# Bias tiles and router weights loaded ahead of their use, and the fourth scatter product in bank 6

## The edit

Three things are changed. GpSimd loads all eight bias tiles and masks them before the attention begins; in the 16 turns it then loads the next tile as soon as a turn has used one, and masks it one step later. The router's weights and bias are loaded after the last Gram level, ahead of the attention, into other places of the expert arena; the place of `logT` moves with them. The fourth scatter product goes to bank 6, which is free once ScalarE has read the transposed hidden values (`hT`), in place of bank 0. The unread products while VectorE picks are 5 in place of 3 in layer 0 and 6 in place of 5 in layer 1.

```diff
-SCAT_BANKS = (0, 1, 7, 0)
+SCAT_BANKS = (0, 1, 7, 6)
...
-        wr = area(33, [KC, 32], M)
-        brt = area(34, [16], M)
-        logT = area(34.25, [T], M)
+        wr = area(36, [KC, 32], M)
+        brt = area(37, [16], M)
+        logT = area(33, [T], M)
...
                 if l == 0:
                     pe.wait_ge(mod_rows, 6)
                     spread(N_EARLY)
-                    keep_clock(7, 3)
+                    keep_clock(7, 5)
                 else:
-                    keep_clock(7, 5)
+                    keep_clock(7, 6)
...
-            def scatter(sems, n, buf):
+            def scatter(sems, n, buf, taken_T):
...
                     if i == 3:
-                        pe.wait_ge(sems["sc_add"], n * 4 + 1)
+                        pe.wait_ge(sems["hT"], taken_T)
...
-                        scatter(s, n - 1, (n - 1) % 2)
+                        scatter(s, n - 1, (n - 1) % 2, n + 1)
...
-            pool.wait_ge(gram, len(LEVELS))
-            for i in range(4):
-                load_bias(i)
-            for i in range(BH * NT):
+            def mask_bias(i):
                 pool.wait_ge(b_dma[i % N_BIAS], 32 * (i // N_BIAS + 1))
                 Gp.tensor_tensor(bias[i % N_BIAS], bias[i % N_BIAS], cst[:, C_COLM:C_COLM + T],
                                  ALU.add).then_inc(b_ready, 1)
-                if i == 2:
-                    for tt in range(NT):
-                        power(ro_ready, tt + 1, rstdo[:, tt * H:(tt + 1) * H], ssq[:, tt * H:(tt + 1) * H], ro_rstd)
-                if i + 4 < BH * NT:
-                    if i + 4 >= N_BIAS:
-                        pool.wait_ge(sc_max, i + 5 - N_BIAS)
-                    load_bias(i + 4)
+
+            def readout_power(tt):
+                power(ro_ready, tt + 1, rstdo[:, tt * H:(tt + 1) * H], ssq[:, tt * H:(tt + 1) * H], ro_rstd)
+
+            pool.wait_ge(gram, len(LEVELS))
+            for i in range(N_BIAS):
+                load_bias(i)
+            for i in range(N_BIAS):
+                mask_bias(i)
+            pool.wait_ge(gram, NLEV)
+            for twice in range(2):
+                pool.dma_start(wr[:, :, 16 * twice:16 * twice + 16],
+                               w_router.rearrange("(p k) e -> p k e", p=P)).then_inc(s_rt, 16)
+            pool.dma_start(brt, b_router.rearrange("(a e) -> a e", a=1).to_broadcast([P, 16])).then_inc(s_rt, 16)
+            readout_power(0)
+            for i in range(N_BIAS, BH * NT):
+                pool.wait_ge(sc_max, i + 1 - N_BIAS)
+                load_bias(i)
+                if i == N_BIAS + 1:
+                    readout_power(1)
+                if i > N_BIAS:
+                    mask_bias(i - 1)
+            mask_bias(BH * NT - 1)
...
             pool.wait_ge(gain_done, 3)
             for n in range(3):
                 load_columns(n)
-            pool.wait_ge(y_done, 2 * NT)
-            for twice in range(2):
-                pool.dma_start(wr[:, :, 16 * twice:16 * twice + 16],
-                               w_router.rearrange("(p k) e -> p k e", p=P)).then_inc(s_rt, 16)
-            pool.dma_start(brt, b_router.rearrange("(a e) -> a e", a=1).to_broadcast([P, 16])).then_inc(s_rt, 16)
```

More of the change, by code:

```diff
@@ L947, in experts @@
                         pe.wait_ge(s["PT"], n + 1)
-                        scatter(s, n - 1, (n - 1) % 2)
+                        scatter(s, n - 1, (n - 1) % 2, n + 1)
                     down(s, n, landed_pair(n, "d"))
                 pe.wait_ge(s["sc_add"], 4 * (end - 1))
-                scatter(s, end - 1, (end - 1) % 2)
+                scatter(s, end - 1, (end - 1) % 2, end)
                 return go
@@ L968, in overflow_pair @@
                 down(s, n, weights("d"))
-                scatter(s, n, 0)
+                scatter(s, n, 0, n + 1)
             def moe(l):
```

## What the kernel has to compute

```python
# neighbourhood_attention: 8 heads, a learnt bias, keys in a window of columns
s_win = einsum('bqhd,bqkhd->bhqk', q_blk, k_win) * scale + bias
s_ctx = einsum('bqhd,bchd->bhqc', q_blk, k_ctx) * scale
p = softmax(concatenate([s_win, s_ctx], axis=-1))

# grouped_moe, once per layer
s = sigmoid(u @ w_router)
sb = s + b_router
# best group of 4 experts, then top 2 in it; gates from s
for e in range(N_EXPERTS):
    h = silu(u @ w_gate[e]) * (u @ w_up[e])
    y = y + gates[..., e:e + 1] * (h @ w_down[e])
```

## Baseline

| | before |
|---|---|
| time, median of 3 (us) | 895.33 (895.09 to 896.81) |
| the profiled execution's own time (us) | 896.22 |
| its span (us) | 894.3 |
| mean granted TensorE clock | 0.968 |
| PE busy | 813.6 us, 91% |
| DVE / ACT / POOL busy | 334.6 / 204.5 / 62.2 us |
| chain of waits: DMA of the router's bias | 1% of the span |
| the output projection's end, first expert weights asked for | 342.7 us |
| transfers' share of time in 400 to 558 us, rate | 9 tenths or more in every slice, 427 GB/s |
| the last up weights of layer 0 asked for | 550.86 us |
| the products that use them start | 579.70 us |

### Its profile

The page is one execution under the profiler, slowest core; times in us unless marked ns, Lnnn a source line. Parts: engine busy times, 40 slices in busy tenths (PEclk is TensorE's granted clock), DMA queues, the critical chain, the costliest instruction groups (busy, mean ns, idle before and its releaser), DMA issues.

```text
span 894.3 us, 10136 instructions
## 1 busy us (share of the span) xinstructions
PE 813.6 (91%) x4245; PEld 443.6 (50%) x4245; DVE 334.6 (37%) x643; ACT 204.5 (23%) x392; POOL 62.2 (7%) x89
## 2 busy tenths in 40 slices
PE   2699999999997898899999999976899999999992
PEld 0477777567565673545344443434454444444431
DVE  2354228488217734413233222334612323133223
ACT  3124216133115633211111111101311111111111
POOL 3100000000407302100000000000000000000000
PEclk9899999999997999699999999999999999999996
DMA  9977755626949227999999999999239999999941
GB/s 353 413 291 299 290 214 196 264 84 227 284 129 205 16 95 279 428 432 425 427 429 425 430 424 429 427 416 409 101 150 424 428 427 428 427 427 428 427 194 71
DMA packets 35281, 283.30 MB, mean 317 GB/s; under 512 B 3310, under 2 KB 4390, under 8 KB 16800
## 3 DMA queue, kind: packets, MB, share of 16 engines
q1 hardware_dynamic: 32896, 277.88, 75.3%
q0 software_dynamic: 2112, 4.16, 4.0%
q10 hardware_dynamic: 224, 0.57, 0.2%
HBM read 281.53 MB, written 1.05 MB: 316 GB/s over the span
## 4 chain that ended last, share of the span: by engine, by line
PE 77%; DVE 11%; DMA 5%; ACT 3%; issue 3%; POOL 1%; DVEq 0%; ACTq 0%; SPq 0%
PE bank L883 25%; PE bank L907 13%; PE bank L872 7%; PE bank L647 3%; PE bank L644 3%; PE bank L619 3%; PE bank L620 3%; PE bank L621 3%; PE bank L561 3%; DMA sb_ring<-in_w_mod 3%; DVE sb_moe_arena L1600 2%; PE bank L920 1%; DMA sb_moe_arena<-in_b_router 1%; DVE sb_mixer_arena L1417 1%; PE bank L733 1%
## 5 line engine op out<-in xcount | busy, mean ns | idle before, releaser
L883 PE MATMUL bank<-sb_ring_b,sb_moe_arena 128*64 128x512 f32 x512 | 141.3, 594 | 0.0
L883 PE MATMUL bank<-sb_ring,sb_moe_arena 128*64 128x512 f32 x512 | 141.2, 594 | 0.0
L883 PEld LDWEIGHTS bank<-sb_ring,sb_moe_arena 128*64 128x64 f32 x512 | 44.7, 137 | 67.8 <-issue 67.7
L883 PEld LDWEIGHTS bank<-sb_ring_b,sb_moe_arena 128*64 128x64 f32 x512 | 44.5, 137 | 67.4 <-issue 67.0
L907 PE MATMUL bank<-sb_ring,sb_moe_arena 128*64 128x512 f32 x256 | 70.8, 595 | 1.6 <-ACT sb_moe_arena L1243 1.6
L907 PE MATMUL bank<-sb_ring_b,sb_moe_arena 128*64 128x512 f32 x256 | 70.8, 595 | 0.0
L872 PEld LDWEIGHTS bank<-sb_moe_arena 128*128 128x128 f32 x512 | 62.9, 204 | 15.6 <-issue 15.6
L872 PE MATMUL bank<-sb_moe_arena 128*128 128x128 f32 x512 | 65.9, 291 | 4.1 <-DVE sb_moe_arena L1678 4.1
L561 PE MATMUL bank<-sb_ring,sb_small 128*32 128x512 f32 x384 | 48.8, 634 | 14.3 <-DMA sb_ring<-in_w_mod 14.2
L1204 ACT ACTIVATE sb_moe_arena<-bank,sb_mod2T 128x128 f32<-128x128 f32 (+1 forms) x72 | 27.9, 468 | 143.8 <-PE bank L872 138.4
L1689 DVE TENSOR_TENSOR sb_moe_arena<-sb_moe_arena,bank 128x512 f32<-128x512 f32 x16 | 16.8, 1052 | 114.1 <-PE bank L883 114.1
(11 more groups left out here) (232 smaller groups left out, 1004.9 us busy)
## 6 DMA issues: line engine op xcount, KB each, us to landing
sb_ring<-in_w_mod SPq DMA_DIRECT2D x24, 2048.0 KB, 12.6
sb_ring_b<-in_w_gate SPq DMA_DIRECT2D x16, 2048.0 KB, 16.0
sb_ring_b<-in_w_up SPq DMA_DIRECT2D x16, 2048.0 KB, 18.8
sb_ring<-in_w_down SPq DMA_DIRECT2D x16, 2048.0 KB, 22.9
sb_ring<-in_w_gate SPq DMA_DIRECT2D x16, 2048.0 KB, 17.5
sb_ring_b<-in_w_down SPq DMA_DIRECT2D x16, 2048.0 KB, 19.5
sb_ring<-in_w_up SPq DMA_DIRECT2D x16, 2048.0 KB, 19.7
sb_ring<-in_w_in SPq DMA_DIRECT2D x8, 2048.0 KB, 17.4
```

Of the source, the lines that this page charges most:

```text
L883: last = mm(bank[64 * e:64 * e + 64, :], xT[:, k, 64 * e:64 * e + 64], w[e][:, k * F:(k + 1) * F], start=k == 0, stop=k == KC - 1, tile_po ...
```

## Forecast, written ahead of the run

Three places, each with another limit: VectorE's bias wait, TensorE's routing pause and clock, the scatter's fourth product; weight transfers cap layer 0. Sum 1.2 + 6 + 3.9 = 11.1 us, from 895.3 to 884.3 us, range 880.5 to 890.

## Timing with the edit

The edit saved 0.79% of the run time.

| | before | changed |
|---|---|---|
| median (us) | 896.60 (895.09 to 898.44, 8 runs) | 889.06 (886.44 to 892.55, 8 runs) |
| ratio, 95% interval | | 0.9921 (0.9898 to 0.9944) |
| the profiled execution's own time (us) | 896.22 | 889.55 |
| its span (us) | 894.3 | 887.8 |
| mean granted TensorE clock | 0.968 | 0.973 |

The change makes the kernel 0.8% faster, some 7 us. Lines of the page of the changed kernel, which answer to those of before: busy time, the chain of waits by line, and the two groups of gate and up products with the idle time ahead of them.

A forecast was written before the change was run, and what follows sets the result against it.

The forecast's parts named there:

- The attention's wait for a bias tile: In the attention, VectorE's one wait for a masked bias tile, 1.16 us, goes; 1.2 us is carried to the end.
- The routing: At layer 0's routing, about 3.7 us off the picking of experts, with full clock about 7 us together.
- The picture that the second routing keeps its clock: Second routing, pauses under a microsecond, keeps clock 1.00 until picking ends; the first, after its pause, averages 0.53.
- The gather at full clock: Layer 0's gather at 369.54 us would take 3.8 us in place of 6.76, without the pause before it.
- The scatter: Fourth scatter product of each pair starts sooner: fourteen times 0.38 us is 5.3 us, half in each layer.
- That layer 0 can't take its whole gain: Layer 0 gets 6 us of its 7 + 2.7, as transfers are busy throughout and weights land hardly earlier.
- 3.7 us to spare: Layer 0's last up weights, asked for at 550.86 us, land 25.1 us later, 3.7 us before their products.
- Layer 1: Layer 1 gains 2.7 us from the scatter and 1.2 us of its gather from one more unread product.
- The feared way to the other side: At the routing the clock falls anyway, layer 0 waits for weights with clock down: about 897.5 us; slower had chance 0.02.

## Afterwards

### Why the prediction was right in its outcome and off in its parts

The prediction was 884.3 us, from 880.5 to 890; the measured median of 889.06 us lies near its upper end. The forecast started from 895.33 us, the median of three runs (less 11.1 us that is 884.2); eight runs of the kernel before give 896.60. Of the forecast gain of 11.1 us about 7.5 came.

The main cause of the outcome: the change frees TensorE and VectorE in four places, some 15 us in all, but in layer 0 the expert weights arrive at a fixed rate, and about half of it is waited for there.

A pair of experts needs 12.58 MB, which take 29.5 us at the measured 427 GB/s, while TensorE with the change needs 27.67 us for a pair where its weights are there; in the changed kernel the last pairs of layer 0 follow each other every 29.36 us. That this is the cause is shown by a cut of the bytes. With half of each down weight tile of layer 0 left unloaded, the changed kernel took 880.93 us in place of 889.06, and the kernel before, cut in the same way, 896.28 in place of 896.6; the cut changed kernel has its pairs 27.67 us apart. So the change is worth 15.4 us without this limit and 7.5 with it.

What survives is what lies ahead of the first request for weights (attention) and in layer 1, and only 3.4 us of what lies between: the last up products of layer 0 start 236.9 us after the first request in the kernel before, and 233.6, 233.6 and 233.8 us in the three kernels that load the router's weights early and all bytes, whether bank 6 is used or not. Of these 3.4 us some 1.0 was time to spare. The other 2.4 us are weights that land earlier behind their first request, chiefly since the router's small loads no longer pass among them: in the 8 us from 4 us behind the first request the transfers moved 340 GB/s before and 432 after, which makes 0.74 MB, by estimate 1.7 us of the stream.

- The attention's wait for a bias tile, put at 1.2 us: the mechanism was right, the size too small. With the bias tiles ahead alone, the stretch from the last Gram level to the first weights was 98.1 us in place of 100.4, and the time's ratio 0.9966 (0.9950 to 0.9981). The one wait that the trace names is 1.16 us; but in the changed kernel the add of the fourth tile came 1.47 us behind the third in place of 3.27, the sixth and the tenth came 0.85 and 0.70 us nearer to the ones before them, and smaller shifts both ways make it 2.6 us from the first add to the last. What sets those steps is not shown. The reloads of bias tiles stand in the chain now and hold up the 13th add by 0.3 us.
- The routing, from the first request for weights to the first gate products, put at 7 us: it came to 7.7 us. Where TensorE had stood for 3.46 us it stands for 0.63, and from 356 to 361 us the granted clock is 1.00 in place of 0.50. The pause and the number of unread products were changed together in every run, so which of them keeps the clock isn't told apart; the clock was 1.00 ahead of the first unread product already. The picture that the second routing keeps its clock because its pauses are under a microsecond was read wrongly: it has one of 1.55 us, ahead of the products that follow the unread ones.
- The gather at full clock, a part of those 7 us: it took 3.81 us in the changed kernel, but 5.44 in the profiles with the router's loads alone and with the fourth scatter product put back in bank 0. The first gate products came as early there (26.0 us after the first request, against 25.8), since another wait ended last, told below.
- The scatter, put at 0.38 us for each pair: 0.50 us. Pairs of layer 1 follow each other every 27.67 us in place of 28.17. The estimate counted the gap ahead of the fourth product and not the slower step behind it, of 0.34 us where the others have 0.23.
- That layer 0 can't take its whole gain, since the transfers are busy throughout: right, and the most useful step. Its working is the step that failed. I gave layer 0 6 us: 3.7 us to spare, since the last up weights were read as landing 25.1 us behind their request, and the rest for asking earlier. The 25.1 us was the median of two transfers, and the products wait for both; the second takes 27.4 us, so the spare time was 1.0 us. With the scatter change alone, which frees only half a microsecond a pair, the last up products waited 2.04 us and layer 0 gained 0.5 us up to them. The changed kernel gained 3.4 us there, 2.4 us of it from the stream as told above and not from asking earlier. Behind it the clock took and gave: the products behind the last wait took 8.78 us in place of 7.09, at a granted clock of 0.81, and the first pooling products of layer 1 took 5.57 us in place of 7.25. From the first request to layer 1's first gather the profiles have 306.1 us before, 302.2 in the changed kernel, 300.4 with the fourth product back in bank 0 and 300.6 with the router's loads alone. So gains of 3.9, 5.8 and 5.5 us stand beside the 6 us, but not for its reasons: where that number came near, it was luck. The faster pooling products are in the kernel before with fewer bytes too, so they aren't put down to the change.
- Layer 1, put at 3.9 us: 3.6 us by the trace, all of it scatter; its first gather still took 5.34 us against 5.42, so the 1.2 us expected of one more unread product did not come. TensorE still stands 1.46 us ahead of that gather. The sum came near because this term was too large by 1.1 us and the scatter's was too small by 0.9.
- Not foreseen: in the profiles the stretch up to the last Gram level, whose order of work the change doesn't touch, took 242.24 us before and 245.83 us after. Other kernels had 242.5 to 245.2, and the one with the scatter change alone, which touches nothing there, 243.8. The lateness begins with the first transfers: a request of 57.68 us comes at 61.28. One profile of each can't tell chance from an effect of the change; without it the sum of the stages is 10.1 us, near the forecast, and the medians say 7.5.
- The feared way to the other side was that the clock falls at the routing in spite of the change, and again while layer 0 waits for weights. At the routing it didn't show; a fall behind a wait for weights did, for 1.7 us in one of four profiles that have the wait.

The Trainium skill, page "HBM Reference", section "Specifications (TRN2)", says that a core which streams alone measures about 425 GB/s, bounded by its DMA engines; the trace agrees, with 427 GB/s at a busy share of 1.01. At the trace's 427 GB/s a pair's weights take 29.5 us, and the pair takes 29.36.

### What to carry to other kernels

Before adding up what TensorE saves, work out how long the bytes of one period take at the rate that the trace shows, and find when the last transfer of a group lands, not the median one; in this kernel the spare time was 1.0 us, where the median had promised 3.7, and savings behind the first request were cut by 7.3 us. Time saved ahead of the first request keeps its full worth, as the stream starts earlier too: with the bias tiles alone, 2.3 us were saved there and nothing was given back. And small loads are best kept out of a stretch in which large transfers set the pace. To see whether a stage is held by its transfers, cut bytes from it in both kernels: the one that doesn't get faster wasn't held.

### What the runs showed of the hardware

The same small load lands far sooner in a quiet stretch. DMA issues of the kernel before and then of the changed kernel (KB each, us to landing):

```profile
sb_moe_arena<-in_b_router POOLq DMA_DIRECT2D x1, 8.0 KB, 10.2
```

```profile
sb_moe_arena<-in_b_router POOLq DMA_DIRECT2D x1, 8.0 KB, 2.7
```

Small loads also slow the large ones. In the 8 us from 4 us behind the first request for expert weights, the transfers moved 340, 337 and 346 GB/s in three kernels that load the router's weights and bias in this stretch, and 432, 428 and 430 in three that load them earlier, at a busy share of 1.00 or 1.01 in all six.

A wait that was hidden came up. ScalarE's copies of the first gather also wait until GpSimd has multiplied a gate by `pool_scale`, whose 512 KB come through the same busy transfers. The timeline of the changed kernel:

```profile
365.49 2.35 POOL L1894 TENSOR_TENSOR sb_moe_arena<-sb_moe_arena 128x1024 f32<-128x1024 f32 x1 [12.09 <-DMA sb_moe_arena<-in_pool_scale]
367.87 1.51 ACT L1204 ACTIVATE sb_moe_arena<-bank,sb_mod2T 128x128 f32<-128x128 f32 x4 [9.06 <-POOL sb_moe_arena L1894]
```

Before, the gather's own end released these copies; now the multiply does, and TensorE stands for 1.38 us ahead of the first gate products. That is why a gather of 3.81 or of 5.44 us made no difference.

A wait of 2.03 or 2.04 us ahead of the last up products was followed by products of 8.78 us, at a granted clock of 0.81, in the changed kernel, and by products of 7.09 us in three others, at 1.00. Why they differ stays open.
